# Transposed projections of a hybrid decoder block: three matmuls of 256 columns in place of one of 512 and one of 256

### What does this kernel compute?

```python
def reference(x, norm1_g, w_in, b_gate, w_ret_o, w_moba_o, w_out, norm2_g, w_up, w_down, normf_g):
    h = rms_norm(x, norm1_g)                       # x: 1 x 256 x 1024, float32
    z = h @ w_in                                   # 1024 x 6656
    rq, rk, rv, rg, mq, mk, mv, gr, gm = split(z)
    ret = group_rms(retention(rq, rk, rv)) * silu(rg)
    y_ret = ret @ w_ret_o                          # 1024 x 1024
    y_moba = moba_attention(mq, mk, mv) @ w_moba_o # 512 x 1024
    merged = sigmoid(gr + b_r) * y_ret + sigmoid(gm + b_m) * y_moba
    x = x + merged @ w_out                         # 1024 x 1024
    h2 = rms_norm(x, norm2_g)
    x = x + square(relu(h2 @ w_up)) @ w_down       # 1024 x 4096, 4096 x 1024
    return rms_norm(x, normf_g)
```

### Which lines change?

The transposed products are issued as three matmuls of 256 columns, all accumulated into PSUM columns 0 to 255. `side` and its copy and addition are gone, and VectorE multiplies PSUM with the norm's factor itself, so the eighteen multiplications of GpSimd are gone as well (of the first output, VectorE copies PSUM and multiplies later). In the up projection ScalarE applies ReLU on the way out of PSUM and VectorE squares. The two outputs under the gates are multiplied straight from PSUM.

```diff
-            def make_side(o):
-                output_wait(act, o)
-                if o > 0:
-                    act.wait_ge(out_read, o)
-                nc.scalar.copy(side[:, :, :], pair[o % 2][:, :, T:]).then_inc(side_made, 1)
...
-            def add_side(o, s, parity, into):
-                dve.wait_ge(side_made, s + 1)
-                nc.vector.tensor_tensor(into, pair[parity][:, :, 0:T], side[:, :, :], ALU.add).then_inc(out_read, 1)
+            def scaled(o, into):
+                output_wait(dve, o)
+                nc.vector.tensor_tensor(into, pair[o % 2][:, :, 0:T], factors, ALU.mult).then_inc(out_read, 1)
...
-            def up_side(used, n, half):
+            def up_relu(used, n, half):
                 act.wait_ge(units_used, used)
-                act.wait_ge(out_read, O_OUT + n)
-                nc.scalar.copy(side[:, :, :], pair[(O_UP + half) % 2][:, :, T:]).then_inc(side_made, 1)
+                if type(n) is not int or n > 0:
+                    act.wait_ge(hid_made, n)
+                nc.scalar.activation(up_sum, pair[(O_UP + half) % 2][:, :, 0:T], ACT.Relu).then_inc(relu_made, 1)
...
             def gated(o, pair_of_tiles, first_gate, between=None):
-                add_side(o, S_RET + o - O_RET, o % 2, branch[:, :, :])
-                dve.wait_ge(out_read, o + 1)
+                output_wait(dve, o)
...
-                nc.vector.tensor_tensor(g, branch[:, :, :], g, ALU.mult).then_inc(gated_made, 1)
+                nc.vector.tensor_tensor(g, pair[o % 2][:, :, 0:T], g, ALU.mult).then_inc(out_read, 1)
...
             def hidden_sum(n, half):
-                add_side(None, S_UP + n, (O_UP + half) % 2, up_sum)
-                dve.wait_ge(out_read, O_OUT + n + 1)
-                nc.vector.scalar_tensor_tensor(out=up_sqr, in0=up_sum, scalar=0.0, in1=up_sum,
-                                               op0=ALU.max, op1=ALU.mult).then_inc(hid_made, 1)
+                dve.wait_ge(relu_made, n + 1)
+                nc.vector.tensor_tensor(up_sqr, up_sum, up_sum, ALU.mult).then_inc(hid_made, 1)
...
-                    whole = (into[:, :], view_hi[:, k, col:col + P], moving[:, k, :, :])
-                    left = (into[:, 0:T], view_lo[:, k, col:col + P], moving[:, k, 0, :])
-                    if k < k_tiles - 1:
-                        nc.tensor.matmul(*whole, start=(k == 0), stop=False)
-                        ins = nc.tensor.matmul(*left, start=False, stop=False)
-                    else:
-                        nc.tensor.matmul(*left, start=False, stop=False)
-                        ins = nc.tensor.matmul(*whole, start=False, stop=True)
+                    for j, (view, part) in enumerate(((view_hi, 0), (view_lo, 0), (view_hi, 1))):
+                        ins = nc.tensor.matmul(into[:, 0:T], view[:, k, col:col + P], moving[:, k, part, :],
+                                               start=(k == 0 and j == 0), stop=(k == k_tiles - 1 and j == 2))
```

More of the change, by code:

```diff
@@ L51 @@
 O_QK, O_NAT, O_GATE, O_RET, O_MOBA, O_OUT, O_UP = 0, 8, 13, 21, 25, 29, 31
-S_QK, S_GATE, S_RET, S_MOBA, S_UP = 0, 8, 16, 20, 24
 MLP_CHUNKS = 8
@@ L116, in hybrid_block @@
         nat_c = sb("nat_c", [P, 2, 512])
-        side = sb("side", [P, 2, T])
         scratch = sb("scratch", [P, 3 * P])
@@ L170, in hybrid_block @@
         out_read = sem("out_read")
-        side_made = sem("side_made")
+        relu_made = sem("relu_made")
         const_half = sem("const_half")
@@ L183, in hybrid_block @@
         xt_lo = sem("xt_lo")
-        scaled_made = sem("scaled_made")
         rg_sig = sem("rg_sig")
@@ L209, in hybrid_block @@
         gate_sig = sem("gate_sig")
-        gated_made = sem("gated_made")
         merged_made = sem("merged_made")
@@ L367, in _ @@
             power(ms_made, 1, 0, rstd_made, 2)
[L369 to L378, removed]
             for i in range(MOBA_HEADS):
-                if i:
-                    scaled(O_GATE + i - 1, gates[:, 2 * i - 2:2 * i, :])
                 if i % 2 == 0:
@@ L385, in _ @@
                     power(ret_ms, i // 2 + 1, 2, ret_rstd, 2)
-            scaled(O_RET - 1, gates[:, 14:16, :])
             for m in range(4):
-                pool.wait_ge(gated_made, 4 + m + 1)
+                pool.wait_ge(out_read, O_MOBA + m + 1)
                 if m >= 2:
@@ L445, in _ @@
                 hi_quarter(1, q)
-            make_side(O_QK)
             x_squares(1)
@@ L451, in _ @@
             for u in range(U_QK + 1, U_NAT):
-                if u > 1:
-                    make_side(O_QK + u - 1)
                 for v in prepared(u):
@@ L456, in _ @@
             for u in range(U_NAT, U_GATE):
-                if u == U_NAT:
-                    make_side(O_NAT - 1)
                 if u in (U_NAT + 2, U_NAT + 4):
@@ L519, in _ @@
                     moba_copy(i - 1)
-                    make_side(O_GATE + i - 1)
                     if i % 2 == 0:
@@ L534, in _ @@
             for u in range(U_RET, U_MOBA):
-                make_side(O_RET - 1 + u - U_RET)
                 make_hi(*unit(u + AHEAD))
@@ L541, in _ @@
                 elif u == U_RET + 1:
-                    act.wait_ge(scaled_made, S_RET)
+                    act.wait_ge(out_read, O_RET)
                     sigmoids(8)
@@ L547, in merged_out @@
                 nc.scalar.copy(act_a[:, 2 * m:2 * m + 2, 0, :], merged[:, m % 2, :, :]).then_inc(merged_hi, 1)
-            make_side(O_RET + 3)
             make_hi(*unit(U_MOBA + AHEAD))
-            make_side(O_MOBA)
             for m in range(4):
-                if m < 3:
-                    make_side(O_MOBA + m + 1)
                 merged_out(m)
@@ L582, in hidden_out @@
                 nc.scalar.copy(act_c[:, 2 * half:2 * half + 2, 0, :], up_sqr).then_inc(hid_hi, 1)
-            def up_side(used, n, half):
+            def up_relu(used, n, half):
                 act.wait_ge(units_used, used)
-                act.wait_ge(out_read, O_OUT + n)
-                nc.scalar.copy(side[:, :, :], pair[(O_UP + half) % 2][:, :, T:]).then_inc(side_made, 1)
+                if type(n) is not int or n > 0:
+                    act.wait_ge(hid_made, n)
+                nc.scalar.activation(up_sum, pair[(O_UP + half) % 2][:, :, 0:T], ACT.Relu).then_inc(relu_made, 1)
             for half in range(2):
-                up_side(U_MLP + half + 1, half, half)
+                up_relu(U_MLP + half + 1, half, half)
                 make_hi(*unit(U_MLP + half + AHEAD))
@@ L597, in mlp_slots @@
             def mlp_slots(c, last):
-                up_side(39 + 4 * c, 2 * c + 2, 0)
+                up_relu(39 + 4 * c, 2 * c + 2, 0)
                 make_hi(UP_A[0], UP_A[1] + 1 + c)
@@ L604, in mlp_slots @@
                 make_hi(DOWN_A[0], DOWN_A[1] + 1 + c)
-                up_side(41 + 4 * c, 2 * c + 3, 1)
+                up_relu(41 + 4 * c, 2 * c + 3, 1)
                 if last:
@@ L653, in make_lo @@
                                         ALU.subtract).then_inc(lo_made, 1)
-            def add_side(o, s, parity, into):
-                dve.wait_ge(side_made, s + 1)
-                nc.vector.tensor_tensor(into, pair[parity][:, :, 0:T], side[:, :, :], ALU.add).then_inc(out_read, 1)
+            factors = rstd_row[:, :].rearrange("p (a t) -> p a t", a=1).to_broadcast([P, 2, T])
+            def scaled(o, into):
+                output_wait(dve, o)
+                nc.vector.tensor_tensor(into, pair[o % 2][:, :, 0:T], factors, ALU.mult).then_inc(out_read, 1)
             nc.vector.memset(ones[:, :], 1.0).then_inc(ones_made, 1)
[L663 to L667, removed]
             def lo_quarter(u, q):
@@ L687, in _ @@
                 lo_quarter(1, q)
-            branch_out(O_QK, S_QK)
+            output_wait(dve, O_QK)
+            nc.vector.tensor_copy(branch[:, :, :], pair[0][:, :, 0:T]).then_inc(out_read, 1)
             dve.wait_ge(sq_made, 4)
@@ L703, in _ @@
             nc.vector.tensor_copy(rstd_row[:, :], p_logits[:, 0:T]).then_inc(row_made, 1)
+            dve.wait_ge(row_made, 1)
+            dve.wait_ge(out_read, 1)
+            link(nc.vector.tensor_tensor(qk[:, 0:2, :], branch[:, :, :], factors, ALU.mult))
             for u in range(U_QK + 1, U_NAT):
                 if u > 1:
-                    branch_out(O_QK + u - 1, S_QK + u - 1)
+                    scaled(O_QK + u - 1, qk[:, 2 * u - 2:2 * u, :])
                 for v in prepared(u):
@@ L732, in _ @@
                 if u == U_NAT:
-                    branch_out(O_NAT - 1, S_GATE - 1)
+                    scaled(O_NAT - 1, qk[:, 14:16, :])
                 elif (u - U_NAT) % 2 == 0:
@@ L809, in _ @@
                 if i > 0:
-                    o = O_GATE + i - 1
-                    branch_out(o, S_GATE + i - 1)
+                    scaled(O_GATE + i - 1, gates[:, 2 * i - 2:2 * i, :])
                     if i % 2 == 0:
@@ L827, in _ @@
                         ret_lo(i // 2)
-            gated_count = [0]
             def gated(o, pair_of_tiles, first_gate, between=None):
```

(19 more changed lines are left out.)

### What does the profiler show before the change?

How to read it: one execution, slowest core, us unless ns; L and a number is a source line. 1 busy time by engine, 2 the same in 40 slices (tenths; PEclk the granted TensorE clock), 3 DMA queues, 4 the chain that set the end, 5 groups by cost and what they waited for, 6 DMA issues and landing times.

```text
span 426.2 us, 5543 instructions
## 1 busy us (share of the span) xinstructions
PE 417.2 (98%) x2136; PEld 350.2 (82%) x2136; DVE 267.7 (63%) x298; ACT 211.2 (50%) x275; POOL 41.3 (10%) x32
## 2 busy tenths in 40 slices
PE   7999999999999999999999999999999999999993
PEld 7888888887878778788888888888888888888882
DVE  2875755555567777557587679655666555556615
ACT  5855545433455554597427176444444444444423
POOL 0064210000011112230150000000000000000001
PEclk9999999999999999999999999999999999999998
DMA  8998765565423335375616738766666666550002
GB/s 266 357 349 268 248 205 169 198 228 191 163 100 98 100 102 172 123 243 201 198 31 186 277 98 277 229 194 191 195 197 197 197 197 196 178 186 30 0 0 98
DMA packets 52321, 76.02 MB, mean 178 GB/s; under 512 B 1328, under 2 KB 38480, under 8 KB 52304
## 3 DMA queue, kind: packets, MB, share of 16 engines
q1 hardware_dynamic: 52144, 75.71, 54.9%
q10 hardware_dynamic: 160, 0.07, 0.1%
HBM read 74.73 MB, written 1.05 MB: 178 GB/s over the span
## 4 chain that ended last, share of the span: by engine, by line
PE 96%; DMA 1%; issue 1%; DVE 0%; ACT 0%; POOLq 0%; POOL 0%; DVEq 0%
PE pair L1007 30%; PE bank L1238 20%; PE pair L1039 18%; PE pair L1008 15%; PE pair L1011 4%; PE pair L1010 2%; DMA nat_b<-x_dram 1%; PE bank L1124 1%; PE bank L1108 1%; PE bank L1106 1%; PE bank L1116 1%; PE bank L1059 0%; PE bank L1132 0%; PE bank L1153 0%; PE bank L1214 0%
## 5 line engine op out<-in xcount | busy, mean ns | idle before, releaser
L652 DVE TENSOR_TENSOR w_lo<-w_raw,w_hi 128x2048 fp32r<-128x2048 f32 x65 | 150.3, 2316 | 42.6 <-ACT w_hi L402 42.6
L402 ACT CAST w_hi<-w_raw 128x2048 fp32r<-128x2048 f32 x65 | 123.7, 1910 | 23.8 <-PE pair L1039 22.1
L1007 PE MATMUL pair<-act_b,w_hi 128*128 128x512 f32 x280 | 100.6, 398 | 0.0
L1007 PE MATMUL pair<-act_a,w_hi 128*128 128x512 f32 x224 | 82.6, 408 | 0.0
L1238 PE MATMUL bank<-w_hi,act_c 128*128 128x512 f32 x256 | 81.2, 390 | 0.0
L1008 PE MATMUL pair<-act_b,w_lo 128*128 128x256 f32 x280 | 78.7, 281 | 0.0
L1039 PE MATMUL pair<-w_hi,act_a 128*128 128x512 f32 x224 | 70.0, 391 | 0.0
L1008 PE MATMUL pair<-act_a,w_lo 128*128 128x256 f32 x224 | 63.1, 282 | 0.0
L1007 PEld LDWEIGHTS pair<-act_b,w_hi 128*128 128x128 f32 x280 | 52.8, 188 | 11.5 <-issue 0.2
L1238 PEld LDWEIGHTS bank<-w_hi,act_c 128*128 128x128 f32 x256 | 48.1, 188 | 9.5
L1008 PEld LDWEIGHTS pair<-act_b,w_lo 128*128 128x128 f32 x280 | 53.0, 189 | 1.6
(11 more groups left out here) (128 smaller groups left out, 416.8 us busy)
## 6 DMA issues: line engine op xcount, KB each, us to landing
w_raw<-w_in_dram SPq DMA_DIRECT2D x24, 1024.0 KB, 5.1
w_raw<-w_up_dram SPq DMA_DIRECT2D x16, 1024.0 KB, 5.5
w_raw<-w_down_dram SPq DMA_DIRECT2D x16, 1024.0 KB, 4.9
w_raw<-w_ret_o_dram SPq DMA_DIRECT2D x4, 1024.0 KB, 5.0
w_raw<-w_out_dram SPq DMA_DIRECT2D x4, 1024.0 KB, 6.2
w_raw<-w_in_dram SPq DMA_DIRECT2D x4, 512.0 KB, 8.3
w_raw<-w_moba_o_dram SPq DMA_DIRECT2D x2, 1024.0 KB, 5.1
nat_b<-x_dram SPq DMA_DIRECT2D x2, 512.0 KB, 5.7
```

Of the source, the lines that this page charges most:

```text
L402: nc.scalar.copy(w_hi[:, slot, :], w_raw[:, slot, :]).then_inc(hi_made, 1)
L652: nc.vector.tensor_tensor(w_lo[:, slot, :], w_raw[:, slot, :], w_hi[:, slot, :].bitcast(F32), ALU.subtract).then_inc(lo_made, 1)
L1007: nc.tensor.matmul(*whole, start=(k == 0), stop=False)
```

### What were the times without the change?

| | us |
|---|---|
| median of 3 runs | 427.69 |
| profiled execution, span | 426.2 |
| TensorE matmul busy | 417.2 (98%), 2136 matmuls |
| TensorE weight load busy | 350.2 (82%), 2136 loads |
| VectorE busy | 267.7 (63%) |
| ScalarE busy | 211.2 (50%) |
| GpSimd busy | 41.3 (10%) |
| mean granted TensorE clock | 0.996 |

### What was predicted before the run?

TensorE was taken to bound the kernel, with 96% of the chain of waits. To 427.7 us the prediction added 5.5 us for 608 pairs turned into triples and nothing for the removed work: 433.2 us, range 426.8 to 437.5 us.

### Did it help?

Slower: a run takes 1.1% more time than it did.

| | before | after |
|---|---|---|
| median | 427.51 us (427.19 to 427.87) | 432.34 us (432.22 to 433.46) |
| ratio | | 1.0113, 95% interval 1.0097 to 1.0129 |
| profiled execution, span | 426.2 us | 430.5 us |
| TensorE matmuls, weight load busy | 2136, 350.2 us | 2744, 382.4 us |
| VectorE / ScalarE / GpSimd busy | 267.7 / 211.2 / 41.3 us | 246.2 / 199.4 / 12.7 us |

A forecast was written before the change was run, and what follows sets the result against it.

The forecast's parts named there:

- The removed copies, additions and multiplications: Side-half copies, VectorE's additions and GpSimd's multiplications: off the path, since TensorE doesn't wait, so removing them frees about nothing.
- The price of a 256 that follows another 256: TensorE, where the last two row blocks meet: 0.12 us read, 0.1205 us taken, so three cost 0.3615 us.
- The surplus of 9 ns for each of the 608 pairs: Transposed products on TensorE: three matmuls cost 0.009 us over a pair's 0.3525 us; 608 pairs add 5.5 us.
- A fixed 14 ns on top of the columns for each matmul: TensorE: each matmul costs its columns at 2.4 per ns plus 14 ns, so a 256 costs 0.1205 us.
- Weight loads can follow fast enough: TensorE: loads keep up with the short matmuls, since eight transposes with a load each went at 0.109 us apiece.
- The opposite fear: TensorE: weight loads not quite hidden behind 256 columns bring 0.124 us a matmul, some 439 us; no separate chance given.
- The strongest way to the other side: TensorE: 256s cost about 0.115 us as in mixed pairs, three 0.345 us, ending at 423.1 us; chance of faster 0.15.

### Why was the prediction right, and where its terms were off?

The main cause, outright: the kernel waits for TensorE nearly all the time (96% of the chain that ended last, before and after), and three matmuls of 256 columns take it longer than one of 512 and one of 256: 0.360 us against 0.3525 us in the retention output. Both stream 768 columns, which take 0.320 us. The three pay a surcharge of 13 ns three times; the pair pays it twice and some 5 ns for its uneven mix, which leaves a difference of 7.5 ns. With the three matmuls alone, and the side half, its copy, its addition and GpSimd's multiplications kept, the kernel took 432.05 us, as slow as the full change at 432.34 us. With the rest of the change alone, and the two matmuls of before, it took 427.28 us, as fast as before at 427.40 us. So the loss comes from the matmuls, and none of it from the rest.

- *The removed copies, additions and multiplications are worth nothing.* Right. VectorE, ScalarE and GpSimd have 62 us less work together, and the kernel that has only this part of the change is at 0.9994 of before, interval 0.9984 to 1.0003. The only waits of TensorE on record, before and after, are two of 1.1 to 1.2 us each in the first ten microseconds, so a shorter way from PSUM to the next operand changed no start of a matmul.
- *The price of a 256 that follows another 256, taken as 0.1205 us.* Right within 1 ns: 0.1200 us in the retention output and 5.75 / 48 = 0.1198 us in the up projection. It could be read before the change was made, at the place where two matmuls of 256 columns already stood next to each other, once in each row of pairs that add up to one output. The mean spacing of a 256 in a mixed pair would have misled: over the whole kernel before, the next start comes 0.117 us later on average, and the 512 pays, 0.235 us instead of the 0.227 us that it costs among its like. Such a pair costs 0.3525 us, 5 ns more than 0.120 and 0.227 us together. A pair is to be priced as a whole.
- *The surplus of 9 ns for each of the 608 pairs.* A little too large, and this is the term that was mis-sized: in the retention output it was 0.360 - 0.3525 us, and an up unit grew from 5.63 to 5.75 us, 7.5 ns for each of 16 pairs. At 7.5 ns the sum is 4.6 us where 5.5 us were forecast, and the median rose by 4.8 us. The price of the pair was right; the excess lies in the triple, forecast at 0.3615 us, because 0.5 ns too much for one matmul is counted three times in each of 608 triples, 0.9 us in all.
- *A fixed 14 ns on top of the columns for each matmul.* It gave the right figure at 256 and 512 columns at full clock (13 and 14 ns), but as a rule it fails, so that it held at the size of the change was in part luck. With 96, 128, 192 and 224 columns the spacing stayed at 0.1117 us, the pace of one 128 x 128 load of weights for each matmul; with weights of 64 columns instead of 128 a 256 cost 0.1140 us; and at half clock 0.2133 us, with no surcharge. The Trainium skill (TensorE: Matmul & The Clock Gate, Back-to-back issue gap) gives, for the gap of a single isolated matmul at full clock, columns divided by 2.4 plus 2.5 ns, which makes estimates of 109 ns for 256 and 216 ns for 512. This kernel, where each matmul brings its own load, has 120 and 227 ns, and for it the measurement decides. What the remaining 11 ns are was not settled.
- *Weight loads can follow fast enough.* Right as far as it goes, with little to spare. The forecast took 0.109 us from a row of transposes; for the products, loads alone allow a matmul every 0.1117 us and the change asks for one every 0.120 us. Had the split gone below 256 columns, its price would have been that floor. But fitting in isn't being free: in a run whose up projection had weights of 64 columns, each 256 cost 6 ns less, 18 ns for three, so the load has a share in the price of a short matmul. The opposite fear, loads that would make each matmul 0.124 us and the kernel some 439 us, had a price that no row shows, and 0.120 us was measured in its place.
- *The strongest way to the other side, three at 0.115 us each and 423.1 us in all.* It didn't come about: that figure was the cheap half of an uneven pair, not a pace that TensorE kept up in a row of such matmuls, where each took 0.120 us.

### What carries over to other kernels?

Where TensorE sets the time, count what each matmul costs beyond its columns before cutting a wide one in two: here 13 ns at 256 columns, and from 224 down to 96 columns 0.1117 us whatever the number of columns, while each brings its own 128 x 128 weights (fp32r). Relieving engines that TensorE doesn't wait for bought nothing here, although 62 us of busy time went away. To price a sequence that the kernel doesn't have yet, look for the place in its trace where two of the new neighbours already meet, and average over many such places, since the timeline is rounded to 10 ns.

### What did the runs show of the hardware?

- Spacing of matmuls with a 128 x 128 float32 (fp32r) load each, at full clock: 0.1117 us for 96 to 224 columns, 0.120 us for 256, 0.227 us for 512.
- A mixed row of 512 and 256 columns costs more than its members among their like: 0.3525 us a pair, against 0.227 + 0.120 us.
- The record of a weight load gets shorter with its columns: 188 ns for 128, 134 ns for 64, 108 ns for 32. Yet narrower weights didn't help the matmuls in proportion: at 256 moving columns 0.1178 us with 32 columns of weights, 0.1140 us with 64. That 32 are slower than 64 was not expected, and why is open: they ran in different stages, but with 128 columns of weights these two stages were alike, 0.1200 and 0.1198 us.
- In the kernel that used only 64 of the 128 rows for the queries and keys, the granted clock fell to 0.50 (1.2 GHz) at about 8 us, before its first matmul of 64 rows. In the 3 us before that, TensorE was busy for 1.96 us. The clock stayed at 0.50 for some 100 us, with TensorE busy without a gap from 10 us on, mostly on matmuls of 64 rows. It was back at 0.98 in the window from 110 us, about 4 us after a row of matmuls of 128 rows and 512 columns had begun. Why it stayed low for so long this one profile doesn't tell; the changed kernel, with 128 rows, was at 1.00 in the same stretch.
